# Decayed keys and x1 turned by DMA transposes in place of TensorE's products with the identity

### What is the reference?

```python
h = rms_norm(x, norm_pre[i])
proj = h @ w_in[i]
qA, fA, iA, gA, qB, kB, vB, gB, aB, zA, zB = jnp.split(proj, split_points, axis=-1)
...
# both branches, chunk by chunk with a carried state:
#   S_t = diag(exp(log_g_t)) S_{t-1} + k_t v_t^T ;  o_t = S_t^T q_t
o_a = head_rms_norm(gated_linear_attention_chunked(...), ...) * jax.nn.silu(gA)
o_b = head_rms_norm(gated_linear_attention_chunked(...), ...) * jax.nn.silu(gB)
y = jax.nn.sigmoid(zA) * (o_a @ w_branch_a[i]) + jax.nn.sigmoid(zB) * (o_b @ w_branch_b[i])
y = y @ w_out[i]
x = x + rms_norm(y, norm_post[i])                 # x1
e = rms_norm(p[i] @ w_ple[i], norm_ple[i])
x = x + jax.nn.sigmoid(x @ w_ple_gate[i]) * e
```

### Which lines change?

SyncE issues a DMA transpose for each block of 128 channels of a slice's keys (128 x 512, 24 in all) once VectorE has written it, into buffers for a whole slice; `states` waits for these. For tiles 0 to 11 of the row stage it issues a DMA transpose of x1 (128 x 1024 bf16) after the cast, and `gate_proj` waits for it. `k_rows`, `copy_kt`, and `x1_cols` and `copy_x1T` of tiles 0 to 11 go; tiles 12 to 15 stay as they were. The loads of x slice 3 and of the staged weights stand behind transposes in SyncE's order.

```diff
+            def keys_turned(j, s, b):
+                sp.wait_ge(v_kT, j + 1)
+                if s >= 2:
+                    sp.wait_ge(p_st, 4 * (s - 1))
+                sp.dma_start_transpose(out=kt(s)[:, :, b, :], in_=kT[s % 2][:, b, :]).then_inc(d_kt[s % 2], 16)
...
+            x_slice(1)
+            x_slice(2)
+            for b in range(4):
+                keys_turned(b, 0, b)
+            x_slice(3)
+            for p in range(14):
+                hh = p + 2
+                s, i = divmod(hh, 2)
+                j0 = first_block(hh)
+                if hh < 8:
+                    keys_turned(j0, s, 2 * i)
+                    keys_turned(j0 + 1, s, 2 * i + 1)
+                else:
+                    keys_turned(j0, s, i)
+                if p == 7:
+                    staged(0)
+                    staged(1)
+                elif 8 <= p < 11:
+                    staged(2 * (p - 7))
+                    staged(2 * (p - 7) + 1)
...
+            def x1_turned(t):
+                sp.wait_ge(a_x1b, t + 1)
+                if t >= 2:
+                    sp.wait_ge(p_gt, 2 * (t - 1))
+                if t == 0:
+                    sp.wait_ge(g_oT, 32)
+                sp.dma_start_transpose(out=x1T[t % 2], in_=x1b).then_inc(d_x1T[t % 2], 16)
...
                 sp.dma_start(out=xC(t), in_=x_d[t * 128:(t + 1) * 128, :]).then_inc(d_xc[t % 2], 16)
+                if t >= 1:
+                    x1_turned(t - 1)
...
                 if t >= 1:
-                    act.wait_ge(p_xtr, t)
+                    act.wait_ge(d_x1T[(t - 1) % 2], 16 * ((t - 1) // 2 + 1))
                 act.activation(out=x1b, in_=xC(t), func=AF.Copy).then_inc(a_x1b, 1)
...
-                    copy_x1T(t - 1)
...
-                copy_kt(G0)
                 mask_scores(G0)
...
             def states(G):
-                pe.wait_ge(v_kt, G + 1)
+                S, tt = divmod(G, 4)
+                pe.wait_ge(d_kt[S % 2], 16 * (4 * min(S // 2 + 1, 2) + 2 * max(S // 2 - 1, 0)))
...
-                k_rows(G1)
                 scores(G1)
...
-                if cols is not None:
-                    x1_cols(cols)
...
-                pe.wait_ge(a_x1T, t + 1)
+                if t < 12:
+                    pe.wait_ge(d_x1T[t % 2], 16 * (t // 2 + 1))
+                else:
+                    pe.wait_ge(a_x1T, t - 11)
```

More of the change, by code:

```diff
@@ L117, in build_nc, with kt @@
         kT = [at("kT%d" % i, W2 + 8192 * i + 4096, [4, 512], BF16) for i in range(2)]
-        vb, kt, smk, U = [[at("%s%d" % (n, i), W3 + 2048 * m + 1024 * i, [4, 128], BF16) for i in range(2)]
-                          for m, n in enumerate(("vb", "kt", "smk", "U"))]
+        vb, smk, U = [[at("%s%d" % (n, i), W3 + 2048 * m + 1024 * i, [4, 128], BF16) for i in range(2)]
+                      for m, n in enumerate(("vb", "smk", "U"))]
+        ktA = [at("ktA%d" % i, WA + 4096 * i, [4, 4, 128], BF16) for i in range(2)]
+        ktB = [at("ktB%d" % i, W2 + 8192 * i + 6144, [4, 2, 128], BF16) for i in range(2)]
+        def kt(S):
+            return (ktA if S < 4 else ktB)[S % 2]
         Gst = at("Gst", W3 + 8192, [4, 128], F32)
@@ L203, in build_nc @@
         v_x1 = sem("v_x1")
+        d_kt = [sem("d_kt%d" % i) for i in range(2)]
+        d_x1T = [sem("d_x1T%d" % i) for i in range(2)]
         d_out = [sem("d_out%d" % i) for i in range(2)]
@@ L213, in build_nc @@
         v_sc, v_kT, v_cs, v_d, v_qT, v_rr, v_dl = [sem(n) for n in ("v_sc", "v_kT", "v_cs", "v_d", "v_qT", "v_rr", "v_dl")]
-        p_v, p_kt, p_sc, p_o, p_st, p_ss = [sem(n) for n in ("p_v", "p_kt", "p_sc", "p_o", "p_st", "p_ss")]
-        v_v, v_kt, v_smk, v_G, v_u = [sem(n) for n in ("v_v", "v_kt", "v_smk", "v_G", "v_u")]
+        p_v, p_sc, p_o, p_st, p_ss = [sem(n) for n in ("p_v", "p_sc", "p_o", "p_st", "p_ss")]
+        v_v, v_smk, v_G, v_u = [sem(n) for n in ("v_v", "v_smk", "v_G", "v_u")]
         a_sq, a_rl, a_rs, g_U, g_oT, g_wab = [sem(n) for n in ("a_sq", "a_rl", "a_rs", "g_U", "g_oT", "g_wab")]
@@ L241, in _, with x_slice @@
             sp.dma_start(out=maskc, in_=maskc_d).then_inc(d_mc, 16)
-            for s in range(1, 4):
+            def x_slice(s):
                 for c in range(4):
@@ L251, in _, with staged @@
                                  in_=xT_d[s, :, 2 * c:2 * c + 2, :]).then_inc(d_x[s][c], 16)
-            sp.wait_ge(v_hT, 24)
-            for k in range(8):
-                if k >= 2:
+            def keys_turned(j, s, b):
[3 more added lines that the diff above has]
+                sp.dma_start_transpose(out=kt(s)[:, :, b, :], in_=kT[s % 2][:, b, :]).then_inc(d_kt[s % 2], 16)
+            def staged(k):
+                if k < 2:
+                    sp.wait_ge(v_hT, 24)
+                else:
                     sp.wait_ge(g_wab, k - 1)
                 sp.dma_start(out=stage[k % 2], in_=wab_d[:, k, :]).then_inc(d_stg[k % 2], 16)
+            x_slice(1)
[18 more added lines that the diff above has]
+                    staged(2 * (p - 7) + 1)
             sp.wait_ge(p_v, 32)
@@ L272, in _ @@
                 sp.dma_start(out=xC(t), in_=x_d[t * 128:(t + 1) * 128, :]).then_inc(d_xl[t - 12], 16)
+                if t == 12:
+                    x1_turned(11)
                 if t < 14:
@@ L330, in scaled_rows @@
                     pool.wait_ge(v_const, 1)
+                    pool.wait_ge(p_st, 16)
                 if k == 4:
@@ L717, in cast_x1_halves @@
                     act.wait_ge(v_x1, 2 * (t - 12) + hf + 1)
-                    if hf == 0:
-                        act.wait_ge(p_xtr, t)
+                    if hf == 0 and t == 12:
+                        act.wait_ge(d_x1T[11 % 2], 16 * 6)
+                    elif hf == 0:
+                        act.wait_ge(p_xtr, t - 12)
                     ins = act.activation(out=x1b[:, hs], in_=xC(t)[:, hs], func=AF.Copy)
@@ L723, in copy_x1T @@
             def copy_x1T(t):
-                act.wait_ge(p_xtr, t + 1)
-                if t >= 2:
-                    act.wait_ge(p_gt, 2 * (t - 1))
+                act.wait_ge(p_xtr, t - 11)
+                act.wait_ge(p_gt, 2 * (t - 1))
                 act.activation(out=x1T[t % 2], in_=bankb(7).rearrange("p (k c) -> p k c", k=8),
@@ L754, in _ @@
                 sum_gates(9 + 2 * t)
-            copy_x1T(11)
             e_squares(11, ne)
@@ L857, in copy_v @@
                 dve.tensor_copy(out=vb[G % 2].rearrange("p h c -> p (h c)"), in_=bankf(bank)).then_inc(v_v, 1)
[L859 to L865, removed]
             def mask_scores(G):
@@ L954, in _ @@
                     state(G0)
-                    copy_kt(G1)
                     mask_scores(G1)
@@ L1004, in _ @@
                 weigh(n0 + 1)
-                if p == 14:
-                    copy_kt(G1)
                 mask_scores(G1)
@@ L1154, in o_sums @@
                 pe.matmul(bankf(7), lhsT=ones, rhs=sqo[G % 2], start=True, stop=True).then_inc(p_ss, 1)
[L1156 to L1167, removed]
             def scores(G):
@@ L1172, in scores @@
                 t0 = tt * 128
+                pe.wait_ge(v_kT, slice_blocks_done(S))
                 pe.wait_ge(v_qT, slice_blocks_done(S))
@@ L1210, in states @@
                     if G < 16:
-                        ins = pe.matmul(bank4(6)[:, h, :], lhsT=kt[G % 2][:, h, :], rhs=vb[G % 2][:, h, :], start=True,
+                        ins = pe.matmul(bank4(6)[:, h, :], lhsT=kt(S)[:, tt, h, :], rhs=vb[G % 2][:, h, :], start=True,
                                         stop=True)
@@ L1214, in states @@
                         pr = slice(64 * (h % 2), 64 * (h % 2) + 64)
-                        ins = pe.matmul(bank4(6)[pr, h // 2, :], lhsT=kt[G % 2][:, h // 2, pr], rhs=vb[G % 2][:, h, :],
+                        ins = pe.matmul(bank4(6)[pr, h // 2, :], lhsT=kt(S)[:, tt, h // 2, pr], rhs=vb[G % 2][:, h, :],
                                         start=True, stop=True)
@@ L1263, in _ @@
                 if p == 0:
-                    k_rows(G0)
                     scores(G0)
@@ L1338, in x1_cols @@
                 pe.wait_ge(a_x1b, t + 1)
-                if t >= 1:
-                    pe.wait_ge(a_x1T, t)
+                if t == 12:
+                    pe.wait_ge(d_ident, 16)
+                if t > 12:
+                    pe.wait_ge(a_x1T, t - 12)
                 else:
@@ L1346, in x1_cols, with unit @@
                 ins.then_inc(p_xtr, 1)
-            def unit(n, after_v, cols=None, first=True, rest=True):
+            def unit(n, after_v, first=True, rest=True):
                 s, fb = divmod(n, 8)
@@ L1450, in _ @@
             pe.wait_ge(v_smk, 32)
-            pe.wait_ge(v_kt, 31)
             pe.wait_ge(v_G, 31)
@@ L1461, in _ @@
                 else:
-                    if t == 1:
-                        x1_cols(0)
                     e_proj(t - 1, ne)
@@ L1471, in _ @@
                     ne += 1
-                unit(9 + 2 * t, False, t if t >= 1 else None)
+                unit(9 + 2 * t, False)
             e_proj(11, ne)
```

### What did one profiled run look like?

The page is one execution under the profiler, slowest core; times in us unless marked ns, Lnnn a source line. Parts: engine busy times, 40 slices in busy tenths (PEclk is TensorE's granted clock), DMA queues, the critical chain, the costliest instruction groups (busy, mean ns, idle before and its releaser), DMA issues.

```text
span 626.5 us, 11071 instructions; the slowest of 8 cores (618.1 to 626.5 us)
## 1 busy us (share of the span) xinstructions
PE 571.5 (91%) x3100; PEld 264.6 (42%) x3100; DVE 371.1 (59%) x641; ACT 367.0 (59%) x609; POOL 184.4 (29%) x184
## 2 busy tenths in 40 slices
PE   2869689869989999999899989999999999999896
PEld 0324345434434444444344434444444444444442
DVE  0476776995778877777434224444354545455476
ACT  5497887667667777778525434444444445544464
POOL 2010102331243543543414433234323233333200
PEclk9989999989989999999899989999999999999999
DMA  8987220009100397200560571102222221221033
GB/s 166 198 173 207 90 69 2 2 14 161 34 1 1 51 166 188 69 2 2 96 107 1 106 164 68 68 2 81 72 67 69 69 50 36 69 101 67 1 121 116
DMA packets 13162, 48.93 MB, mean 78 GB/s; under 512 B 1712, under 2 KB 2096, under 8 KB 11568
## 3 DMA queue, kind: packets, MB, share of 16 engines
q0 software_dynamic: 3744, 17.47, 17.6%
q1 hardware_dynamic: 9360, 30.75, 15.2%
HBM read 57.29 MB, written 8.39 MB: 105 GB/s over the span
## 4 chain that ended last, share of the span: by engine, by line
PE 73%; DMA 8%; ACT 6%; issue 6%; DVE 5%; POOL 1%; DVEq 0%; SPq 0%; ACTq 0%; POOLq 0%
PE bank L1106 50%; PE bank L1137 16%; DMA xT<-xT 2%; DMA xC<-x 2%; DMA WAq<-w_A 2%; DVE cE L821 2%; DMA WAg<-w_A 1%; PE bank L1344 1%; PE bank L1194 1%; PE bank L1180 1%; ACT L536 1%; PE bank L1154 1%; PE bank L1200 1%; DVE vb L857 1%; PE bank L1165 1%
## 5 line engine op out<-in xcount | busy, mean ns | idle before, releaser
L313 POOL TENSOR_TENSOR U<-Gst,dec 128x512 bf16<-128x512 f32 (+1 forms) x30 | 25.6, 852 | 182.2 <-DVE Gst L887 144.6
L349 POOL TENSOR_TENSOR ypT<-ta,tb 128x512 bf16<-128x512 f32 x32 | 40.6, 1268 | 87.2 <-DVE tb L991 87.2
L988 DVE TENSOR_TENSOR ta<-ta,bank 128x512 f32<-128x512 f32 x32 | 22.0, 688 | 72.3 <-PE bank L1106 66.4
L1106 PE MATMUL bank<-hT,Wza 128*128 128x512 bf16 x256 | 60.9, 381 | 0.0
L1106 PE MATMUL bank<-hT,Wzb 128*128 128x512 bf16 x256 | 60.5, 379 | 0.0
L1106 PE MATMUL bank<-Wout,ypT 128*128 128x512 bf16 x256 | 58.0, 379 | 1.7 <-POOL ypT L349 1.7
L1106 PE MATMUL bank<-Wg,x1T 128*128 128x512 bf16 x256 | 57.7, 379 | 0.6 <-ACT x1T L727 0.6
L543 ACT ACTIVATE sqo<-bank 128x512 bf16<-128x512 f32 x32 | 18.9, 591 | 48.4 <-DVE u L897 48.4
L688 ACT ACTIVATE junk_y<-bank 128x512 bf16<-128x512 f32 x32 | 19.1, 598 | 33.4 <-PE bank L1106 33.4
L1106 PEld LDWEIGHTS bank<-Wout,ypT 128*128 128x128 bf16 x256 | 24.8, 98 | 31.6 <-issue 2.4
L1106 PEld LDWEIGHTS bank<-hT,Wzb 128*128 128x128 bf16 x256 | 25.0, 98 | 30.2
(11 more groups left out here) (151 smaller groups left out, 1200.5 us busy)
## 6 DMA issues: line engine op xcount, KB each, us to landing
xT<-xT SPq DMA_DIRECT2D x16, 512.0 KB, 8.5
xC<-x SPq DMA_DIRECT2D x16, 512.0 KB, 4.5
out<-yo SPq DMA_DIRECT2D x12, 512.0 KB, 2.9
stage<-w_ab SPq DMA_DIRECT2D x8, 512.0 KB, 4.3
Wza<-w_z POOLq DMA_DIRECT2D x2, 1024.0 KB, 17.6
Wzb<-w_z POOLq DMA_DIRECT2D x2, 1024.0 KB, 23.8
Wout<-w_out POOLq DMA_DIRECT2D x2, 1024.0 KB, 13.8
Wg<-w_g POOLq DMA_DIRECT2D x2, 1024.0 KB, 19.3
```

The source lines that it names most:

```text
L313: pool.tensor_tensor(out=U[G % 2][:, 0:nb, :], in0=Gst[:, 0:nb, :], in1=dec[S % 2][:, 0:nb, tt:tt + 1].to_broadcast([128, nb, 128]), op=AL ...
L349: pool.tensor_tensor(out=ypT[s % 2][:, fb, :], in0=ta[n % 2], in1=tb[n % 2], op=ALU.add).then_inc(g_yp, 1)
L988: dve.tensor_tensor(out=ta[n % 2], in0=ta[n % 2], in1=bankf(unit_bank(n, 2)), op=ALU.mult).then_inc(v_ya, 1)
L1106: ins = pe.matmul(out, lhsT=l, rhs=r, start=(i == 0), stop=(i == n - 1))
```

### How fast was the old version?

| | |
|---|---|
| time, median of 3 (lowest to highest) | 627.16 us (626.75 to 627.7) |
| profiled execution: time; span of the slowest core | 628.02 us; 626.5 us |
| spans of the 8 cores; granted clocks | 618.1 to 626.5 us; 0.980 to 0.988 |
| busy in the span: PE, DVE, ACT, POOL | 571.5, 371.1, 367.0, 184.4 us |
| chain that ended last: PE, DMA, ACT, issue, DVE | 73%, 8%, 6%, 6%, 5% |
| DMA queue 0 (GpSimd), queue 1 (SyncE): MB, share of 16 engines | 17.47, 17.6%; 30.75, 15.2% |

### What was predicted before the run?

The prediction took TensorE to bound the kernel from about 354 us, and TensorE alternating with VectorE before. Its sum was 627.2 - 6 (mixer work) + 1 (late keys) + 11 (x1's turn) = 633 us, range 613 to 668 us.

### Did it help?

Run time went up by 2.3%.

The changed kernel took 642.19 us (median of 4, 638.99 to 645.05) against 627.43 us before: the ratio is 1.0232, with a 95% interval of 1.0182 to 1.0281, 14.6 us slower.

A forecast was written before the change was run, and what follows sets the result against it.

The forecast's parts named there:

- x1's turn: Row stage: turning x1 by DMA lands about 5.3 us after the cast, so TensorE loses 1.0 us per tile, 11 us.
- two to three times a plain store: Row stage: estimated time of x1's turning transfer, from a 2.1 us plain store of the same 256 KB; about 5.3 us.
- 3.9 us were free: Row stage: time x1's transpose has for issue, transfer and semaphore between the cast's end and the gate's products.
- the break-even: Row stage: x1's transpose breaks even at 4.3 us; TensorE waits for all beyond that, in eleven tiles.
- Keys have time: Mixer: keys are turned a slice ahead, so late at most in the first slice, 1 to 2 us.
- 6 us gained from the mixer's products and copies: Mixer: four products per tile and a VectorE copy go; 0.2 us for each of 31 copies, 6 us.
- almost without a gap from about 354 us: From about 354 us to the end, the chain of waits is TensorE: 18.13 us of products per tile of rows.
- the likeliest case: Whole kernel: the predicted time of 633 us, within a range of 613 to 668 us.
- the keys' gain of 5: Mixer: 6 us won from removed products and VectorE copies, less 1 us for keys late in the first slice.
- the estimated 10.5 us: Row stage: eight DMA turns of 128x128 bf16 in sequence, at the skill's 1309 ns each.

### Why was the prediction right on the side and wrong on the reason?

The change cost 14.6 us, and the main cause is two key transposes that landed behind 3 MB of weight loads: with those loads held until the keys had landed, 10.7 us came back. The prediction had its loss in the row stage.

**x1's turn was to lose about 1 us in eleven tiles, 11 us: wrong.** The step that failed is the size of one term: the transfer was put at two to three times a plain store of as many bytes, 5.3 us from cast to landing. The median is 3.1 us from issue to landing, and the issue comes 0.13 us after the cast; 3.9 us were free and 4.3 us the break-even, and only the slowest (4.7 us) exceed both. With x1 alone turned by DMA the kernel ran at 0.9937 of the time before, a gain of about 4 us where a loss of 11 had been forecast. The mechanism, the room between the cast's end and the gate's products, was right; the size was a guess from a store.

**"Keys have time", late by 1 to 2 us at most: wrong, and here lies most of the loss.** The prediction asked only how far ahead the keys are turned, a slice, and not what else is in flight. In the changed kernel a transpose of 128 KB usually lands in 2.5 us, but the two of slice 2 were issued just behind 3 MB of weight loads of another queue, and landed with these, 20.6 us later; TensorE stood for 12.9 us. With those loads held until slice 2's keys had landed, and nothing else changed, the ratio fell from 1.0232 to 1.0061: 10.7 us, the largest part of the 14.6 us and the main cause. That it is the place and no property of the transpose is shown by plain copies of as many bytes there, in pieces of 256 bytes: 21.1 us to landing.

**SyncE's new order was known from the diff, and not priced.** In the kernel before, the first two staged weights were issued at 82 us, and GpSimd took them up at 224 us; behind the keys of stage 7 they met the load of the gates' weights (Wza and Wzb, 4 MB) and took 23.3 us, in front of GpSimd's decayed states. Their old order alone gave 0.4% (intervals overlap), and 0.6% once branch B's weights no longer collided. In both of these kernels a transpose of slice 4 was late in the same stretch instead (8.6 and 7.3 us).

**6 us gained from the mixer's products and copies: not seen in the time.** TensorE and VectorE did lose that work. With the two collisions mended (branch B's weights held, the staged weights in their old order) the kernel was no faster than the one before (1.0002), and 4 us slower than with x1 alone. In the one profiled execution of each, this is not in the mixer: the first product with Wg starts at 374.3 us, against 377.4 before and 377.3 with x1 alone, so 3 of the 6 us are there. It is in the row stage behind it, 249.2 us against 245.4 with x1 alone, where TensorE waited 5.6 us for x1 against 2.5. So part of x1's gain went once the keys were turned by DMA too; why, and whether other executions lose it in the same place, was not tested.

The prediction also read TensorE's chain as almost without a gap from about 354 us. In the trace before, the chain from 354.2 us is a load of x of 14.4 us and what follows it, and the unbroken products run from 377.4 us; the sum does not use the difference.

The time, 642 us, lay in the range and on the side forecast, 9 us above the likeliest case, and that is luck: x1's loss of 11 us was a gain of about 4, and the keys' gain of 5 (6 won, 1 late) was, by difference, a loss of 18.5.

The Trainium skill, "VectorE: DVE Perf Modes", section "The three transpose paths", gives 1309 ns for a turn of 128x128 bf16 by DMA. No run here turned a single square. In the changed kernel's trace 128x512 took 2.5 us and 128x1024 took 3.1 us from issue to landing, an estimated 0.15 us for each further square (0.6 us / 4); eight squares did not take the estimated 10.5 us of eight such turns in sequence.

The Trainium skill, "DMA: Bandwidth & Descriptors", section "Issuing engines are not separate DMA queues", says that transfers started by ScalarE, SyncE or GpSimd run on the same 16 DMA engines and interleave. The trace fits shared engines: SyncE's transpose took 2.5 us by the median and 20.6 us behind GpSimd's loads.

### What carries over to other kernels?

Before work is moved from an engine to a queue, price the transfer at the worst place where it is issued, not by its median: look which bulk loads are in flight then, in any queue, and for how long. If such a transfer gates the critical engine, hold the bulk load until it has landed, where the load has slack; here one wait was worth 10.7 us. A change that puts new waits into an in-order queue also moves all that stands behind them, and a prefetch that was free may land in the next bulk load.

### What did the runs show of the hardware that was not expected?

A small transfer did not slip past large ones of another queue. When 3 MB of weight loads had been issued just ahead, 128 KB landed 21 to 22 us after the issue, turned (21.6 us) or as a plain copy in 256-byte pieces (21.1 us), and 16.4 us (the mean of two) as a plain copy in rows of 1 KB. The median of the turned ones is 2.5 us.

A long wait also cost clock. Windows of the changed kernel (from, to: us; busy us of TensorE, its weight loads, VectorE, ScalarE and GpSimd; granted TensorE clock, DMA share, GB/s):

```profile
146.00:159.00 13.00, 0.29 (x6) 0.12 (x3) 3.27 (x6) 6.50 (x10) 0.00 (x0) 0.62 0.94 162
159.00:164.00 5.00, 4.81 (x24) 2.21 (x25) 2.19 (x6) 0.00 (x0) 2.52 (x3) 0.63 0.01 3
164.00:180.00 16.00, 16.00 (x106) 7.99 (x104) 10.21 (x19) 9.84 (x15) 2.02 (x2) 1.00 0.09 18
```

After 12.9 idle us the granted clock was 0.63 of the full 2.4 GHz in the next five, so part of them ran at the lower level of 1.2 GHz, and 1.00 after that. Twice the same eight products with WAv show it in the chain:

```profile
160.34 3.02 PE bank L1146 x8
...
173.22 1.85 PE bank L1146 x8
```

They took 1.2 us longer right behind the wait.
